# The opening of a three-block transformer kernel: the first modulation's weights in eight pieces, ahead of the weight units

**Profile.** The page is one execution under the profiler, slowest core; times in us unless marked ns, Lnnn a source line. Parts: engine busy times, 40 slices in busy tenths (PEclk is TensorE's granted clock), DMA queues, the critical chain, the costliest instruction groups (busy, mean ns, idle before and its releaser), DMA issues. The chain is left out here.

```text
span 3126.5 us, 36545 instructions
## 1 busy us (share of the span) xinstructions
PE 2973.9 (95%) x13772; PEld 2314.3 (74%) x13772; DVE 1764.1 (56%) x2902; ACT 1354.1 (43%) x2025; POOL 1092.6 (35%) x538
## 2 busy tenths in 40 slices
PE   6899999999999999999999999999999998999997
PEld 4576677888866667788887677877777885777774
DVE  5677673222257758422213663656777147899885
ACT  4365434223245553422324454223434234777673
POOL 1242344444424324444442554444444431000001
PEclk9999999999999999999998999999999999999999
DMA  6122563443321136474232333634442326999994
GB/s 233 53 61 75 177 201 115 143 133 101 111 95 55 55 129 225 132 306 145 93 114 89 115 122 133 208 97 115 115 115 68 95 95 242 383 382 384 372 373 160
DMA packets 188504, 501.22 MB, mean 160 GB/s; under 512 B 20080, under 2 KB 98032, under 8 KB 172224
## 3 DMA queue, kind: packets, MB, share of 16 engines
q1 hardware_dynamic: 165808, 417.24, 39.2%
q0 software_dynamic: 13200, 49.32, 4.1%
q10 hardware_dynamic: 9344, 32.61, 3.1%
HBM read 463.83 MB, written 35.29 MB: 160 GB/s over the span
## 5 line engine op out<-in xcount | busy, mean ns | idle before, releaser
L3155 POOL TENSOR_TENSOR w_lo<-ring,w_hi 128x1024 fp32r<-128x1024 f32 (+1 forms) x375 | 903.0, 2410 | 1338.6 <-ACT w_hi L1609 1338.3
L752 PE MATMUL banks<-h_lo,w_hi 128*128 128x512 f32 x2104 | 824.5, 392 | 0.0
L1609 ACT ACTIVATE w_hi<-ring 128x1024 fp32r<-128x1024 f32 (+1 forms) x375 | 388.4, 1038 | 540.4 <-DMA ring<-in_w_all 467.1
L751 PE MATMUL banks<-hx_hi,w_hi 128*128 128x512 f32 (+1 forms) x1400 | 587.3, 420 | 12.3 <-DVE tmp L2586 6.1
L753 PE MATMUL banks<-hx_hi,w_lo 128*128 128x512 f32 (+1 forms) x1400 | 551.0, 394 | 0.0
L752 PEld LDWEIGHTS banks<-h_lo,w_hi 128*128 128x128 f32 x2104 | 397.5, 189 | 85.8 <-issue 9.4
L751 PEld LDWEIGHTS banks<-hx_hi,w_hi 128*128 128x128 f32 (+1 forms) x1400 | 264.4, 189 | 125.1 <-issue 56.4
L753 PEld LDWEIGHTS banks<-hx_hi,w_lo 128*128 128x128 f32 (+1 forms) x1400 | 263.9, 189 | 60.2
L751 PE MATMUL banks<-hf_hi,w_hi 128*128 128x512 f32 x704 | 274.7, 390 | 0.2 <-DVE h_lo L2308 0.2
L753 PE MATMUL banks<-hf_hi,w_lo 128*128 128x512 f32 x704 | 274.1, 389 | 0.0
L2628 DVE TENSOR_TENSOR arena<-sgs,banks 128x512 f32<-128x512 f32 x44 | 30.3, 689 | 314.7 <-PE banks L753 314.7
(11 more groups left out here) (473 smaller groups left out, 5446.0 us busy)
## 6 DMA issues: line engine op xcount, KB each, us to landing
ring<-in_w_all SPq DMA_DIRECT2D x352, 512.0 KB, 3.8
arena<-in_w_all SPq DMA_DIRECT2D x26, 2048.0 KB, 9.2
arena<-in_w_all SPq DMA_DIRECT2D x100, 512.0 KB, 4.8
ring<-in_w_all SPq DMA_DIRECT2D x46, 1024.0 KB, 7.0
arena<-in_w_all SPq DMA_DIRECT2D x25, 1024.0 KB, 9.3
x<-in_w_all SPq DMA_DIRECT2D x23, 1024.0 KB, 9.1
abuf<-in_w_all SPq DMA_DIRECT2D x32, 512.0 KB, 5.1
routed<-abuf POOLq DMA_DIRECT2D x1, 12288.0 KB, 51.2
```

What stands on the lines that cost most here:

```text
L751: pe.matmul(bank[0:m, :], upper, hi, start=first, stop=False)
L752: pe.matmul(bank[0:m, :], upper, lo, start=False, stop=False)
L1609: act.activation(hi_at(u)[:, 0:n], raw_at(u)[:, 0:n], ACT.Copy).then_inc(w_upper, 1)
L3155: pool.tensor_tensor(lo_at(u)[:, 0:n], raw_at(u)[:, 0:n], hi_at(u)[:, 0:n], ALU.subtract)\
```

**Old kernel.**

| | before |
|---|---|
| median of 3 runs | 3124.88 us (3121.98 to 3131.87) |
| the profiled execution | 3128.09 us |
| its span | 3126.5 us |
| TensorE busy | 2973.9 us (95%) |
| VectorE busy | 1764.1 us (56%) |
| ScalarE busy | 1354.1 us (43%) |
| GpSimd busy | 1092.6 us (35%) |

**Computes.**

```python
c_act = jax.nn.silu(c)
for l in range(DEPTH):
    mod = c_act @ w_ada[l] + b_ada[l]
    sh_m, sc_m, gt_m, sh_f, sc_f, gt_f = jnp.split(mod, 6, axis=-1)
    h = rms_norm(x, g_mix[l]) * (1.0 + sc_m[:, None]) + sh_m[:, None]
    z = h @ w_in[l] + b_in[l]
    ...
```

**Patch.** The four loads of the first modulation's weights become eight of 1024 KB, and they stand ahead of the first units: two units follow the fourth piece, one the sixth, one the eighth. VectorE waits for each piece by itself, computes the angles after the fourth and inverts the root after the seventh. ScalarE does SiLU and the squares of x before it takes the first two units. The positions are loaded ahead of x. Several pairs of semaphores elsewhere become one each, with the counts adjusted, as in the one such hunk that is shown.

```diff
@@ -611,16 +611,17 @@
                 sp.dma_start(tiles_at[buf], w_all[at:at + size * P].rearrange("(p n) -> p n", p=P)[:, i * D:(i + 1) * D])\
                     .then_inc(sem("wada_in%d" % buf), 16)
 
-            load(2)
             for i in range(4):
                 _, ((at, size), _) = next(ada)
                 src = w_all[at:at + size * P].rearrange("(p n) -> p n", p=P)
-                if i == 3:
-                    sp.dma_start(ada_first[:, 12 * D:14 * D], src[:, 0:2 * D]).then_inc(sem("wada_in3"), 16)
-                    sp.dma_start(ada_first[:, 14 * D:16 * D], src[:, 2 * D:4 * D]).then_inc(sem("last_in"), 16)
-                else:
-                    sp.dma_start(ada_first[:, 4 * i * D:4 * (i + 1) * D], src).then_inc(sem("wada_in%d" % i), 16)
-            load(2)
+                sp.dma_start(ada_first[:, 4 * i * D:(4 * i + 2) * D], src[:, 0:2 * D]).then_inc(sem("ada_pair%d" % i), 16)
+                sp.dma_start(ada_first[:, (4 * i + 2) * D:4 * (i + 1) * D], src[:, 2 * D:4 * D])\
+                    .then_inc(sem("wada_in%d" % i), 16)
+                if i == 1:
+                    load(2)
+                elif i == 2:
+                    load(1)
+            load(1)
             for layer in range(LAYERS):
                 load(MIX.index("ga1") - (1 if layer else 2))
                 load_tile()
...
@@ -1584,10 +1585,10 @@
         def _(act):
             mine = Steps(act, sem("act_steps"))
 
-            act.dma_start(csil, cond[:, 0:D]).then_inc(sem("cond_in"), 16)
+            act.dma_start(csil, cond[:, 0:D]).then_inc(c_in, 16)
             act.dma_start(cst[:, :], consts).then_inc(sem("cst_in"), 16)
+            act.dma_start(pts[1].bitcast(I32), pos_in).then_inc(boot, 16)
             act.dma_start(x[:, :, :], x_in).then_inc(sem("x_in"), 16)
-            act.dma_start(pts[1].bitcast(I32), pos_in).then_inc(boot, 16)
             act.dma_start(vec[:, :], vec1_all[0:P * NV1].rearrange("(p n) -> p n", p=P)).then_inc(vec_in, 16)
             act.dma_start(vec2[:, :], vec2_all).then_inc(sem("vec2_in"), 16)
@@ -1611,12 +1612,12 @@
             def upper_to(u):
                 up_to(u, upper)
 
-            upper_to(1)
-            act.wait_ge(sem("cond_in"), 16)
+            act.wait_ge(c_in, 16)
             act.activation(csil, csil, ACT.Silu).then_inc(sem("c_ready"), 1)
             act.wait_ge(sem("x_in"), 16)
             for k in range(KC):
                 act.activation(h[:, k, :], x[:, k, :], ACT.Square).then_inc(sem("x_squared"), 1)
+            upper_to(1)
 
             def square_roots():
...
@@ -1299,14 +1300,14 @@
                 done(pe, "silu_done", i * 6 + 5)
                 for c in range(QT):
                     mm = pe.transpose(ob[:, c * P:(c + 1) * P], bmT[:, c * P:(c + 1) * P], ident)
-                mm.then_inc(sem("bt_done"), 1)
+                mm.then_inc(sem("b_turned"), 1)
                 for c in range(QT):
                     mm = pe.matmul(sc_b[0][:, c * P:(c + 1) * P], bmT[:, c * P:(c + 1) * P],
                                    cmT[:, c * P:(c + 1) * P], start=True, stop=True)
-                mm.then_inc(sem("cb_done"), 1)
+                mm.then_inc(sem("b_turned"), 1)
                 half_of_h(p + 7, u + 7, 1)
                 half_of_h(p + 8, u + 8, 0)
-                pe.wait_ge(sem("btok_done"), i + 1)
+                pe.wait_ge(sem("b_taken"), 2 * i + 1)
                 done(pe, "xd_done", i * 4 + 3)
                 for c in range(3):
                     if c == 2:
...
@@ -2413,15 +2414,13 @@
 
             dve.wait_ge(sem("c_ready"), 1)
             hold(dve)
-            for n in range(3):
-                dve.wait_ge(sem("wada_in%d" % n), 16)
-                modulate(ada_first[:, 4 * n * D:4 * (n + 1) * D], 4 * n, 4, None)
-            roots_inverted(LAYER.at("norm1", "aux"))
-            angles()
-            dve.wait_ge(sem("wada_in3"), 16)
-            modulate(ada_first[:, 12 * D:14 * D], 12, 2, None)
-            dve.wait_ge(sem("last_in"), 16)
-            modulate(ada_first[:, 14 * D:16 * D], 14, 2, sem("mod_summed"))
+            for n in range(8):
+                dve.wait_ge(sem(("wada_in%d" if n % 2 else "ada_pair%d") % (n // 2)), 16)
+                modulate(ada_first[:, 2 * n * D:2 * (n + 1) * D], 2 * n, 2, sem("mod_summed") if n == 7 else None)
+                if n == 3:
+                    angles()
+                elif n == 6:
+                    roots_inverted(LAYER.at("norm1", "aux"))
 
 
             for layer in range(LAYERS):
```

More of the change, by code:

```diff
@@ L1184, in _ @@
             aux_for(at("fd", "aux"))
-            pe.wait_ge(sem("acs_done"), 1)
+            pe.wait_ge(sem("scanned"), 2)
             for n, src in enumerate((dtT, acs)):
@@ L1437, in _ @@
                         mm = pe.transpose(bank[:, k * P:(k + 1) * P], hT[:, 4 * half + k, t * P:(t + 1) * P], ident)
-                    mm.then_inc(sem("ht_done"), 1)
+                    mm.then_inc(sem("x_turned"), 1)
             for n in range(2):
@@ L1719, in _ @@
                     act.dma_start(v2("dt_bias")[32:48], vec2_all[0:16, VEC2["b_forget"][0]:VEC2["b_forget"][0] + 1],
-                                  allow_slow_non_contiguous=True).then_inc(sem("f_bias"), 16)
+                                  allow_slow_non_contiguous=True).then_inc(sem("vec2_in"), 16)
                     load_vectors(0)
@@ L1870, in _ @@
                         act.wait_ge(sem("mod_summed"), layer + 2)
-                        act.dma_start(csil, cond[:, ds(layer * D + D, D)]).then_inc(sem("c_in"), 16)
+                        act.dma_start(csil, cond[:, ds(layer * D + D, D)]).then_inc(c_in, 16)
                         if layer + 1 < LAYERS:
@@ L1874, in _ @@
                     elif t == 3:
-                        act.wait_ge(sem("c_in"), layer * 16 + 16)
+                        act.wait_ge(c_in, layer * 16 + 32)
                         act.activation(csil, csil, ACT.Silu).then_inc(sem("c_ready"), 1)
@@ L1928, in _ @@
             act.activation(gain[0:32, 0:1], v2("a_log")[0:32], ACT.Exp).then_inc(sem("fd_act"), 1)
-            act.wait_ge(sem("f_bias"), 16)
+            act.wait_ge(sem("vec2_in"), 32)
             produced(act, p)
@@ L1962, in _ @@
             take(1)
-            act.wait_ge(sem("acs_done"), 1)
+            act.wait_ge(sem("scanned"), 2)
             act.dma_start(a_rows, acs[0:32, :]).then_inc(sem("rows_out"), 16)
@@ L1968, in _ @@
             summed(act, at("fd", "aux") + 1)
-            act.activation(cd_tok.rearrange("p a b -> p (a b)"), aux[:, 0:QT * 32], ACT.Exp).then_inc(sem("te_exp"), 1)
+            act.activation(cd_tok.rearrange("p a b -> p (a b)"), aux[:, 0:QT * 32], ACT.Exp).then_inc(sem("fd_act"), 1)
             act.wait_ge(sem("acs_tok_done"), 2)
-            act.activation(te_tok, te_tok, ACT.Exp).then_inc(sem("te_exp"), 1)
+            act.activation(te_tok, te_tok, ACT.Exp).then_inc(sem("fd_act"), 1)
             take(3)
@@ L2183, in _ @@
                 for half in range(2):
-                    act.wait_ge(sem("ht_done"), 2 * t + half + 1)
+                    act.wait_ge(sem("x_turned"), 2 * (QT + t) + half + 1)
                     act.activation(htok[:, t, half * SEQ:(half + 1) * SEQ], (sc_b, pt_b)[half][t % 2], ACT.Copy)\
@@ L2664, in _ @@
             mine(TT(pr[0][FR, :], pr[0][FR, :], sm[0][FR, :], ADD))
-            dve.tensor_tensor_scan(negF[FR, :], pr[1][FR, :], pr[0][FR, :], 0.0, MUL, ADD).then_inc(sem("f_done"), 1)
+            dve.tensor_tensor_scan(negF[FR, :], pr[1][FR, :], pr[0][FR, :], 0.0, MUL, ADD).then_inc(sem("scanned"), 1)
             mine(TT(dtT[DR, :], pts[0][DR, :], sm[0][DR, :], ADD))
@@ L2668, in _ @@
             dve.tensor_tensor_scan(acs[DR, :], pts[1][DR, :], pts[0][DR, :], 0.0, MUL, ADD)\
-                .then_inc(sem("acs_done"), 1)
+                .then_inc(sem("scanned"), 1)
             summed(dve, a)
@@ L2673, in _ @@
             dve.tensor_copy(dt_tok, aux[:, 0:QT * 32].rearrange("p (a b) -> p a b", b=32)).then_inc(aux_free, 1)
-            dve.wait_ge(sem("te_exp"), 1)
+            dve.wait_ge(sem("fd_act"), 3)
             TT(te_tok, aux[:, 0:QT * 32].rearrange("p (a b) -> p a b", b=32), acs_tok, SUB).then_inc(aux_free, 1)
@@ L2677, in _ @@
             dve.sem_inc(sem("acs_tok_done"), 1)
-            dve.wait_ge(sem("te_exp"), 2)
+            dve.wait_ge(sem("fd_act"), 4)
             mine(TT(te_tok, te_tok, dt_tok, MUL))
@@ L2835, in _ @@
                 decays(3)
-                dve.wait_ge(sem("bt_done"), i + 1)
-                tell(dve.tensor_copy(btok.rearrange("p a b -> p (a b)"), ob), sem("btok_done"))
-                dve.wait_ge(sem("cb_done"), i + 1)
+                dve.wait_ge(sem("b_turned"), 2 * i + 1)
+                tell(dve.tensor_copy(btok.rearrange("p a b -> p (a b)"), ob), sem("b_taken"))
+                dve.wait_ge(sem("b_turned"), 2 * i + 2)
                 tell(TT(cbm, sc_b[0].rearrange("p (a b) -> p a b", b=P), tri.unsqueeze(1).broadcast_to([P, QT, P]),
```

(6 more changed lines are left out.)

**Forecast.** VectorE bounds the opening only in appearance: TensorE's in-order chain from the reciprocal ends together with it. VectorE's 6 us saved count nothing, TensorE loses 1 to 2, the split perhaps 1 to 2 more: 3127 us, range 3120 to 3133.

**Outcome.** The edit hardly moved the run time (+0.31%).

| | before | after |
|---|---|---|
| median of 20 runs | 3123.95 us (3115.66 to 3136.81) | 3134.8 us (3128.93 to 3142.52) |
| ratio, 95% interval | 1 | 1.0031 (1.0022 to 1.004) |
| the profiled execution's span | 3126.5 us | 3127.4 us |

The kernel became slower by 0.31%, which is 9.7 us of 3124 (6.9 to 12.5 by the interval).

What follows compares the result with a forecast made beforehand.

Steps and rivals of the forecast that it cites:

- That the time saved on VectorE is worth nothing: In the opening, the product's operand is ready near 45 us instead of 51.55; the 6 us saved gain nothing.
- That the reciprocal's new place, behind the seventh piece, puts TensorE back: In the opening, TensorE's filler ends 1 to 2 us later, near 53, and the first product with it.
- How late it comes by its place: On VectorE in the opening, the reciprocal comes behind the seventh piece at about 38 to 39 us against 36.69.
- GpSimd's hold on VectorE: The first units' split, now in the middle of VectorE's run, may hold the reciprocal back another 1 to 2 us.
- The sum: Whole kernel: TensorE loses 1 to 2 us, the split perhaps another 1 to 2; 3127 us expected.

**Why the prediction was right and wrong.**

The kernel took 3134.8 us, 0.31% more than before; 3127 us had been forecast, in a range up to 3133. The way was right, the size was not.

The main cause is a late start of TensorE's first product. In program order the spread of the inverted roots over the partitions and twelve products that nobody reads, the filler (2.1 and 12.6 us), stand ahead of that product, and both stand behind one reciprocal on VectorE. The change moved the reciprocal from 36.69 to 43.30 us, and the product started 5.75 us later (57.45 against 51.70), 7.4 us after its operand was made. With only the reciprocal moved back in the kernel before, by 8.1 us, the kernel became 0.30% slower (0.16 to 0.44). With all as changed but two filler products instead of twelve, ScalarE took the first finished product at 65.92 us, 1.4 sooner than before (67.27); so the new loads and semaphores cost the opening nothing by another path.

- **That the time saved on VectorE is worth nothing** held, though less was saved: the operand had been forecast near 45 us instead of 51.55, 6 us sooner, and was made at 50.03, 1.5 us sooner. Behind the filler it gained nothing; with two filler products instead of twelve, all else as changed, the product started at 50.35.
- **That the reciprocal's new place, behind the seventh piece, puts TensorE back** held, by the path just told.
- **How late it comes by its place** was right: 38 to 39 us had been forecast, and 38.81 was measured when GpSimd's splits of the first two units (its part of making the weights ready) were moved away from VectorE's work. But one term had been left out: x landed later, the squares of x began at 22.89 instead of 21.15, and the root to be inverted was there at 37.65. So no place would have kept the reciprocal at 36.69: about 1 of the 2.1 us would have been lost in any place.
- **GpSimd's hold on VectorE** is the step that failed, in size. It had been put at "another 1 to 2 us" from a copy of 1.24 us beside one split. It measured 4.5 us (43.30 against 38.81): two splits back to back lie over the angles of the rotation (eight VectorE operations), which took 8.5 us instead of 4.4 (25.54 to 34.03, before 36.79 to 41.20), and a third cost the copy in front of the reciprocal 1.1; with the splits moved away VectorE waited 0.6 us for the seventh piece instead, so 4.5 of these 5.2 us were lost. The copy and the third split ended together, so it lost what was left of one split; the row of longer operations beside two splits, of 2.33 us each when alone, lost 4.1.
- **The sum**: 1 to 2 us for the place and 1 to 2 for the hold make 2 to 4, and 3127 stood at the low end of that. The reciprocal slipped 6.6 us, 2.1 by place and 4.5 by the hold, and ScalarE took the first finished product 6.1 us later (73.33 against 67.27). Added to the 3124.9 us known before, 6.1 would have given 3131, inside the range; what took the time out of the range are some 3.6 us more that these steps do not explain.
- **What stays open** are these 3.6 us: 6.1 us in the opening, 9.7 by the ratio with an interval from 6.9. The kernel before with only the reciprocal moved shows a like gap (6.2 in the opening, 0.30% or 9.4 us in all, interval from 5.0). The merged semaphores, alone in the kernel before, showed no cost: a ratio of 1.0001, with an interval (0.9988 to 1.0014) that ends at 4.4 us and so doesn't rule one out. Single traces don't settle it: against the trace of before, the kernel with only the merges, whose opening had not moved, was 2 us behind at 2576 us, and the stage of the experts alone moved the lag by anything from 12.3 us less to 5.5 more in the six traces. Whether a later start also changes the later stages on average was not settled.

**What to carry to other kernels.**

Before one chain of two that meet is shortened, see where the other one gets its start: here a 0.18 us reciprocal on VectorE started 14 us of in-order work on TensorE, so its place was worth more than 11 us of earlier start for the sums. Products that only keep an engine busy must be counted anew when the wait ahead of them moves: two in place of twelve made the opening 7.4 us shorter, at no lower clock in the first product. Moving them ahead of the wait was not run. And when weights land later, the work that prepares them (here GpSimd's splits) moves too: look up what it will run beside.

**What the runs showed of the hardware.**

GpSimd's split holds VectorE by the operation, not by a share of speed, and which operation depends on its operands. Beside a split, a VectorE operation of only 8 columns took 2.22 us (0.17 alone), VectorE's difference of two SBUF tensors took 1.91 us (0.69 alone), the multiply-and-sum of 1024 columns 2.97 and 3.25 (1.23 alone), a clamp of 512 columns 2.45 (0.43 alone). With GpSimd's splits of the first two units started at 42 instead of 28 us, three multiplications with one operand in PSUM took 1.88 us in all beside splits from 42.18 to 48.26, as long as alone. The Trainium skill (SBUF — State Buffer, section "SBUF: two separate sides") calls the pair of SBUF ports that the two engines share an "exclusive lock, not a bandwidth split", for VectorE's two-port modes and, against a GpSimd operation that reads SBUF, for operations with two inputs in SBUF. The traces agree, with the 1.91 and the 1.88 us above. The clamp has one input; which mode it ran in, no run here shows.

GpSimd lost too: its two splits took 5.64 us beside VectorE's angles, where each takes 2.33 with VectorE idle.
